# Eleven of the twelve low weight parts of the QKV stage made by VectorE, in a two-layer decoder step on eight cores

## The chip, the cores and the metric

The kernel runs on the 8 cores of one Trainium2 chip, each core with its own share of the tokens and its own program data, and with no exchange between cores. The metric is the device time of the slowest core in microseconds: 739.85 us, the median of 3 runs (739.22 to 748.24). Cores 0 to 3 lie on one die, cores 4 to 7 on the other.

## What is computed

One inference step of a decoder with two layers: layer 0 has latent attention, layer 1 a mixture of three dilated attention groups; each layer ends in a squared-ReLU MLP. The change lies in the projection `x @ w_qkv` of layer 1:

```python
def dil_prompt(x, w_qkv, w_o):
    qkv = (x @ w_qkv).reshape(B, S, len(DIL_GROUPS), 3, DIL_HEADS, DIL_HEAD_DIM)
    for gi, (window, dilation) in enumerate(DIL_GROUPS):
        q, k, v = qkv[:, :, gi, 0], qkv[:, :, gi, 1], qkv[:, :, gi, 2]
        parts.append(dilated_group_prompt(q, k, v, dilation, window // dilation, slopes))
    o = merge_groups(parts).astype(x.dtype).reshape(B, S, DIL_HEADS * DIL_HEAD_DIM)
    return o @ w_o, bufs

x = x + yp
x = x + sqrelu_ffn(rmsnorm(x, norm_ffn[layer]), ffn_w_up[layer], ffn_w_down[layer])
```

## The kernel before

Weights stream from HBM in chunks of 128 x 2048 numbers (1 MB) through three raw buffers, `wraw`. Most chunks are used at raised precision: ScalarE copies the chunk into a rounded high part (L1902, a 128x2048 copy), and a second engine subtracts high from raw and writes the low part. TensorE then makes three products for each 128x128 block: high times high (L487), high times low (L488) and low times high (L491). The helper `whole` records all three. High and low of a chunk stand in a slot of `whl`, and this stage has two slots, 0 and 1.

The QKV stage has nine parts in the order `QKV`: query, key of group 0, query, key of group 1, query, key of group 2, then the values of groups 0, 1 and 2. Below they are parts 0 to 8, and each has two chunks, so "3.0" is the first chunk of part 3. The query parts 0, 2 and 4 are multiplied as they lie in `wraw`, with no split (`linear_few`, L499). The key and value parts 1, 3, 5, 6, 7 and 8 are split: twelve chunks.

For a split chunk the order of work is this.

- SyncE issues the load (L1201) once the raw buffer is free. That is when the low part of the chunk three places earlier is made, or, for a query chunk, when TensorE is done with it. Its queue keeps the order of the program.
- ScalarE makes the high part when the load has landed and TensorE has finished the chunk two places earlier among the split ones, which held the same slot.
- The low part follows: before the change by GpSimd for the first chunk of each part (`split_w` of its block, four pieces of 128x512 at L2221) and by VectorE for the second (`chunk_lo`, one 128x2048 subtraction at L1644). The list `VECTOR_LOW` (L373) says which; `low_part` gives TensorE and SyncE the semaphore to wait on.
- TensorE waits for the low part before the chunk's first product (`w_begin`), makes two tiles of 128x260 (`key_tile`) and VectorE takes both out of PSUM (`take_part`, L1698 for queries, L1702 for keys and values). Four PSUM places are in rotation, so TensorE can run three tiles ahead of VectorE.

After the first chunk of the part that follows a key or value part, TensorE turns the finished part into rows (`key_rows`, L945 and L950) and makes a step for the decode sample (`sample_step`, L961 or L969). VectorE takes these in `take_rows` (L1712 to L1716) and `take_sample_step` (L1723 to L1746). The table `STEPS` sets this order for both engines. VectorE's queue keeps its order: the call of `chunk_lo` stands ahead of a `take_part`, and holds up what stands behind it until the high part is there.

Behind the stage come the attention of layer 1, its output projection and the last MLP, whose loads SyncE issues only when TensorE has summed the last tile of the QKV stage.

Of the kernel before, what the change touches and what calls it, by code (L numbers as in the profile page):

```python
# [74 lines left out]
def program(nc, io):  # L75
    with ExitStack() as ctx:
# [260 lines left out]
        QKV = [(0, 0), (0, 1), (1, 0), (1, 1), (2, 0), (2, 1), (0, 2), (1, 2), (2, 2)]  # L337
# [6 lines left out]
        FIRST_KEYS = min(p_ for p_, (gi, part_) in enumerate(QKV) if part_)  # L344
# [10 lines left out]
        OUT0 = 5 + H // 2  # L355
        MLP0 = OUT0 + 4
        QKV0 = MLP0 + 32
# [12 lines left out]
            BEFORE.append(same_slot[-1] if same_slot else OUT0 if slot in (2, 3) else -1)  # L370


        VECTOR_LOW = [OUT0 + 2, OUT0 + 3] + list(range(MLP0 + 5, QKV0, 2)) + [QKV0 + 2 * p_ + 1 for p_, (gi, part_) in enumerate(QKV) if part_]  # L373
        VECTOR_LOW += list(range(WIDE0, CHUNKS))

        def low_part(c):
            if c in VECTOR_LOW:
                return chunk_low_v, VECTOR_LOW.index(c) + 1
            return chunk_low, len([i for i in SPLIT if i <= c and i not in VECTOR_LOW])

# [947 lines left out]
        def _(dve):  # L1328
# [311 lines left out]
            def chunk_lo(c):  # L1640

                dve.wait_ge(chunk_high, SPLIT.index(c) + 1)
                for dst, src in KINDS[c](SLOT[c], c % WR):
                    ins = dve.tensor_tensor(dst(1), src, dst(0).bitcast(F32), ALU.subtract)  # L1644
                ins.then_inc(chunk_low_v, 1)
# [46 lines left out]
            def take_part(p_, c):  # L1692

                gi, part_ = QKV[p_]
                for f in (2 * c, 2 * c + 1):
                    u = z_take()
                    if part_ == 0:
                        free(dve.tensor_tensor(dq[:, gi, f, :], ps[:, 2 * u, 0:TS], rstd[:, OWN:OWN + TS], ALU.mult))  # L1698
                    else:
                        c0 = first_col(gi)  # L1700
                        out = dk[:, gi, f, :] if part_ == 1 else dvT[:, 1 - gi % 2, f, :]
                        free(dve.tensor_tensor(out, ps[:, 2 * u, 0:TK], rstd[:, c0:c0 + TK], ALU.mult))  # L1702

            def take_rows(p_):

                gi, part_ = QKV[p_]
                bank = lambda: 2 + tiles[0] % 2 if p_ == 8 else None
                for t in range(2):
                    if part_ == 1 and t not in kept_rows(gi):
                        continue  # L1710
                    u = z_take(bank())
                    free(dve.tensor_copy((natK if part_ == 1 else dv)[:, gi, t, :], ps[:, 2 * u, :]))  # L1712
                u = z_take(bank())
                if part_ == 2:
                    dve.tensor_copy(vS[:, gi, :], dvT[:, 1 - gi % 2, :, new_col(gi)])
                free(dve.tensor_copy(natS[:, gi, part_ - 1, :], ps[0:SC, 2 * u, :]))  # L1716
# [44 lines left out]

            for kind, p_, c in STEPS:
                if kind == "chunk":
                    if QKV0 + 2 * p_ + 1 in VECTOR_LOW and c == 0:
                        chunk_lo(QKV0 + 2 * p_ + 1)
                    if p_ == FIRST_KEYS and c == 0:
                        dve.wait_ge(state_in, 16 * 7)
                    take_part(p_, c)
                else:
                    take_rows(p_)  # L1770
                    take_sample_step(p_)
# [441 lines left out]
        def _(pool):  # L2213
# [10 lines left out]
            def to_split():  # L2224

                while chunks[0] < len(SPLIT) and SPLIT[chunks[0]] in VECTOR_LOW:
                    chunks[0] += 1
# [230 lines left out]
```

## Time and profile before

| | |
|---|---|
| median of the 3 runs | 739.85 us |
| the profiled execution, in all | 741.4 us |
| its span on the slowest core, core 1 | 739.6 us |
| PE / DVE / ACT / POOL busy on core 1 | 684.5 / 422.3 / 312.7 / 240.3 us |
| granted TensorE clock, mean on core 1 | 0.977 |

PE is TensorE, DVE is VectorE, ACT is ScalarE, POOL is GpSimd, SP is SyncE. All times of rows count from the start of the core's span. A granted clock of 1.00 is 2.4 GHz, one of 0.5 is 1.2 GHz. The profiled execution took 1.8 us more than its longest span and 1.55 us more than the median of the runs.

### The profile page before, as it was taken

How to read it: one execution, taken by the hardware profiler on the slowest of the kernel's cores; microseconds unless marked ns; L12 is line 12 of the kernel's file. 1: busy time of each engine (PE TensorE's matmuls, PEld its weight loads, DVE VectorE, ACT ScalarE, POOL GpSimd, SP SyncE). 2: the span in 40 equal slices, each digit the busy share in tenths (PEclk: the TensorE clock that was granted, in tenths of full speed). 3: DMA queues.
4: the chain of work that ended last, by engine and by line, in shares of the span. 5: the costliest groups of instructions: out<-in, count | busy, mean ns of one | idle time of the engine just before them, and what ended most of it. 6: DMA issues, size and time to landing. Idle time of an engine off the chain costs nothing.

```text
span 739.6 us, 11311 instructions; the slowest of 8 cores (725.7 to 739.6 us)
## 1 busy us (share of the span) xinstructions
PE 684.5 (93%) x4615; PEld 615.0 (83%) x4615; DVE 422.3 (57%) x670; ACT 312.7 (42%) x511; POOL 240.3 (32%) x207
## 2 busy tenths in 40 slices
PE   5789999997799999999999999987979988999996
PEld 5777777774569999999999999987979976888884
DVE  5586665563754765432354544354243765799983
ACT  5333455653614534422334343132131216797761
POOL 0671322304140899724356732032223200000000
PEclk9899999999799999999999999999998999999999
DMA  8502201045241469998576344056453539899940
GB/s 242 188 1 70 61 31 32 31 178 184 82 171 56 170 220 258 248 246 256 180 236 209 115 171 134 38 163 252 170 205 118 178 141 352 294 319 348 345 183 29
DMA packets 23678, 127.68 MB, mean 173 GB/s; under 512 B 3818, under 2 KB 4979, under 8 KB 11130
## 3 DMA queue, kind: packets, MB, share of 16 engines
q1 hardware_dynamic: 22858, 122.24, 50.6%
q0 software_dynamic: 768, 4.72, 1.9%
q8 instruction: 37, 0.61, 0.3%
q14 instruction: 15, 0.12, 0.1%
HBM read 123.19 MB, written 14.75 MB: 187 GB/s over the span
## 4 chain that ended last, share of the span: by engine, by line
PE 80%; DVE 8%; DMA 5%; ACT 3%; issue 2%; POOL 2%; another core or an unknown queue 0%; SPq 0%; DVEq 0%; ACTq 0%
PE ps L487 16%; PE ps L491 15%; PE ps L488 15%; PE ps L719 4%; PE ps L1105 4%; PE ps L1141 4%; DMA wraw<-in_w_qkv 4%; PE ps L499 2%; PE ps L733 2%; PE ps L765 2%; PE ps L1109 2%; PE ps L1146 2%; POOL whl L2221 2%; PE ps L701 1%; DMA xT<-in_xT 1%
## 5 line engine op out<-in xcount | busy, mean ns | idle before, releaser
L2221 POOL TENSOR_TENSOR whl<-wraw,whl 128x512 fp32r<-128x512 f32 (+3 forms) x109 | 126.4, 1192 | 189.0 <-ACT whl L1902 189.0
L1902 ACT ACTIVATE whl<-wraw 128x2048 fp32r<-128x2048 f32 (+3 forms) x69 | 75.3, 1135 | 107.8 <-PE ps L491 56.2
L487 PE MATMUL ps<-hA,whl 128*128 128x260 f32 (+2 forms) x328 | 100.0, 305 | 13.8 <-POOL whl L2221 8.2
L488 PE MATMUL ps<-hA,whl 128*128 128x260 f32 (+2 forms) x328 | 98.8, 302 | 0.0
L491 PE MATMUL ps<-hA,whl 128*128 128x260 f32 (+2 forms) x328 | 97.5, 302 | 0.0
L487 PEld LDWEIGHTS ps<-hA,whl 128*128 128x128 f32 x328 | 64.8, 198 | 14.7 <-POOL whl L2221 8.6
L488 PEld LDWEIGHTS ps<-hA,whl 128*128 128x128 f32 x328 | 64.8, 198 | 0.0
L491 PEld LDWEIGHTS ps<-hA,whl 128*128 128x128 f32 x328 | 64.1, 198 | 0.0
L2221 POOL TENSOR_TENSOR whlB<-wraw,whlB 128x512 fp32r<-128x512 f32 x36 | 48.7, 1386 | 42.4 <-ACT whlB L1902 42.4
L2221 POOL TENSOR_TENSOR uT<-tmp,uT 128x324 fp32r<-128x324 f32 x32 | 39.7, 1256 | 19.9 <-ACT uT L1918 19.9
L1918 ACT ACTIVATE uT<-tmp 128x324 fp32r<-128x324 f32 x32 | 15.2, 475 | 72.3 <-DVE tmp L1384 72.3
L1644 DVE TENSOR_TENSOR whl<-wraw,whl 128x2048 fp32r<-128x2048 f32 x15 | 36.2, 2411 | 16.3 <-ACT whl L1902 16.3
L1383 DVE TENSOR_SCALAR tmp<-ps 128x324 f32<-128x324 f32 x32 | 15.8, 494 | 48.0 <-PE ps L491 44.4
L487 PE MATMUL ps<-uT,whlB 128*128 128x324 f32 x128 | 39.8, 311 | 0.0
L487 PE MATMUL ps<-uT,whl 128*128 128x324 f32 x128 | 39.8, 311 | 0.0
L488 PE MATMUL ps<-uT,whl 128*128 128x324 f32 x128 | 39.8, 311 | 0.0
L491 PE MATMUL ps<-uT,whl 128*128 128x324 f32 x128 | 39.8, 311 | 0.0
L491 PE MATMUL ps<-uT,whlB 128*128 128x324 f32 x128 | 39.8, 311 | 0.0
L488 PE MATMUL ps<-uT,whlB 128*128 128x324 f32 x128 | 39.7, 310 | 0.0
L1902 ACT ACTIVATE whlB<-wraw 128x2048 fp32r<-128x2048 f32 x16 | 30.4, 1905 | 21.4 <-PE ps L491 21.4
L1388 DVE TENSOR_TENSOR ps<-ps,inverse 128x324 f32<-128x324 f32 x16 | 8.0, 502 | 54.9 <-PE ps L491 54.9
L719 PE MATMUL ps<-kh_rows,qh 96*64 96x256 f32 (+2 forms) x96 | 35.5, 492 | 0.8 <-issue 0.7
(353 smaller groups left out, 1755.9 us busy)
## 6 DMA issues: line engine op xcount, KB each, us to landing
wraw<-in_w_up SPq DMA_DIRECT2D x20, 1024.0 KB, 6.8
wraw<-in_w_down SPq DMA_DIRECT2D x20, 1024.0 KB, 8.2
wraw<-in_w_qkv SPq DMA_DIRECT2D x18, 1024.0 KB, 6.8
out_ds<-in_state SPq DMA_DIRECT2D x18, 512.0 KB, 10.0
tail_w<-in_w_up SPq DMA_DIRECT2D x6, 1024.0 KB, 9.4
tail_h<-in_w_up SPq DMA_DIRECT2D x6, 1024.0 KB, 13.3
tail_h<-in_w_down SPq DMA_DIRECT2D x6, 1024.0 KB, 11.2
tail_w<-in_w_down SPq DMA_DIRECT2D x6, 1024.0 KB, 10.3
```

The source lines that it names most:

```text
L487: pe.matmul(ps[:, 2 * u + a, 0:w], hi(k), rhs(k, 0)[:, c], start=first, stop=False)
L488: pe.matmul(ps[:, 2 * u + a, 0:w], hi(k), rhs(k, 1)[:, c], start=False, stop=False)
L491: ins = pe.matmul(ps[:, 2 * u + a, 0:w], lo(k), rhs(k, 0)[:, c], start=False, stop=last)
L499: ins = pe.matmul(ps[:, 2 * u, 0:TS], w(k), rhs(k), start=start and n == 0, stop=stop and n == len(ks) - 1)
L719: ins = pe.matmul(ps[0:nq, 2 * (n % 2) + a, 0:(t + 1) * P], qh[:, h % 4, q0:q0 + nq], kh[:, h % 4, 0:(t + 1) * P], start=True, stop=True)
L1105: pe.matmul(out, h1[:, f, hl, :], hi[:, k * 512:(k + 1) * 512], start=(f == hl == 0), stop=False)
L1141: pe.matmul(ps[:, 2 * a, :], uH[:, j % 2, 2 * part_ + k, hl, :], w[0][:, k, a * 512:(a + 1) * 512], start=(first and k == hl == 0), stop=F ...
L1383: free_link(dve.tensor_scalar(out, z, 0.0, None, ALU.max))
L1644: ins = dve.tensor_tensor(dst(1), src, dst(0).bitcast(F32), ALU.subtract)
L1902: ins = act.activation(dst(0), src, ACT.Copy)
L1918: act.activation(dst, src, ACT.Copy).then_inc(tile_high, 1)
L2221: ins = pool.tensor_tensor(dst[..., c], src[..., c], hi[..., c].bitcast(F32), ALU.subtract)
```

## The change

The list of chunks whose low part VectorE makes now holds both chunks of every key and value part except 1.0, which stays with GpSimd. In VectorE's program the call stands one step ahead: before the tiles of a chunk are taken, the low part of the next chunk is made, if it is in the list.

```diff
-        VECTOR_LOW = [...] + [QKV0 + 2 * p_ + 1 for p_, (gi, part_) in enumerate(QKV) if part_]
+        VECTOR_LOW = [...] + [QKV0 + 2 * p_ + c for p_, (gi, part_) in enumerate(QKV) for c in range(2) if part_ and p_ + c > FIRST_KEYS]
...
             for kind, p_, c in STEPS:
                 if kind == "chunk":
-                    if QKV0 + 2 * p_ + 1 in VECTOR_LOW and c == 0:
-                        chunk_lo(QKV0 + 2 * p_ + 1)
+                    if QKV0 + 2 * p_ + c + 1 in VECTOR_LOW:
+                        chunk_lo(QKV0 + 2 * p_ + c + 1)
```

VectorE, where it ends the sample step of part 1 (`sS`, `prodS`) and goes on to the tiles of query chunk 2.1 (`dq`) and key part 3:

```order
 L1724 TENSOR_REDUCE sS<-prodK 128x8
 L1725 TENSOR_TENSOR prodS<-dq,dk 128x4
+L1644 TENSOR_TENSOR whl<-wraw,whl 128x2048
 L1698 TENSOR_TENSOR dq<-ps,rstd 128x128 x2
 L1644 TENSOR_TENSOR whl<-wraw,whl 128x2048
```

The added row is the low part of 3.0, behind the whole sample step; the last row is the low part of 3.1, which was there before.

VectorE, from the end of the sample step of part 3 to the first value tiles (`dvT`) of part 6:

```order
 L1724 TENSOR_REDUCE sS<-prodK 128x8
 L1725 TENSOR_TENSOR prodS<-dq,dk 128x4
+L1644 TENSOR_TENSOR whl<-wraw,whl 128x2048
 L1698 TENSOR_TENSOR dq<-ps,rstd 128x128 x2
 L1644 TENSOR_TENSOR whl<-wraw,whl 128x2048
-L1702 TENSOR_TENSOR dk<-ps,rstd 128x260 x4
+L1702 TENSOR_TENSOR dk<-ps,rstd 128x260 x2
+L1644 TENSOR_TENSOR whl<-wraw,whl 128x2048
+L1702 TENSOR_TENSOR dk<-ps,rstd 128x260 x2
 L1644 TENSOR_TENSOR whl<-wraw,whl 128x2048
 L1702 TENSOR_TENSOR dvT<-ps,rstd 128x260 x2
```

The first added low part is that of 5.0; the second is that of 6.0, between the two pairs of tiles of part 5, and the four takes are split around it.

GpSimd, at the end of its program, from the last pieces of the first MLP on:

```order
 L2221 TENSOR_TENSOR uT<-tmp,uT 128x324 x2
 L2221 TENSOR_TENSOR whlB<-wraw,whlB 128x512 x4
-L2221 TENSOR_TENSOR whl<-wraw,whl 128x512 x28
+L2221 TENSOR_TENSOR whl<-wraw,whl 128x512 x8
 L76 UNCONDITIONAL_BRANCH
```

Twenty pieces, the low parts of 3.0, 5.0, 6.0, 7.0 and 8.0, are gone; the last chunk of the MLP and 1.0 remain. The instructions of the other three engines and their order stay; TensorE's and SyncE's waits for these five chunks go to VectorE's semaphore.

## Rows read from the trace of the kernel before

**Rows 1.** The page's chain that ended last, shares of the span by engine
```profile
PE 80%; DVE 8%; DMA 5%; ACT 3%; issue 2%; POOL 2%; another core or an unknown queue 0%; SPq 0%; DVEq 0%; ACTq 0%
```

**Rows 2.** The cores: span of each, its mean granted TensorE clock
```profile
core 0: 732.5 us, clock 0.971
core 1: 739.6 us, clock 0.977
core 2: 734.2 us, clock 0.967
...
core 4: 735.2 us, clock 0.972
...
core 6: 735.7 us, clock 0.972
```

**Rows 3.** PE's waits, 470 to 615 us, cores 1, 2, 4, 6: total, times, longest
```profile
PE ps L487 <- POOL whl L2221: 8.2, 2, 5.4
...
PE ps L487 <- POOL whl L2221: 2.4, 2, 1.8
...
PE ps L487 <- POOL whl L2221: 7.2, 2, 5.5
...
PE ps L487 <- POOL whl L2221: 6.4, 2, 3.5
```

**Rows 4.** Chain in order of time, core 1: start us, us, what
```profile
511.69 4.94 POOL whl L2221 x4
...
539.40 7.78 DMA wraw<-in_w_qkv
...
549.25 7.07 POOL whl L2221 x4
```

**Rows 5.** Timeline of PE: cores 1 (two) and 2 (two): start, us, [idle before]
```profile
516.68 0.39 PE L487 MATMUL ps<-hA,whl 128*128 128x260 f32 x1 [2.78 <-POOL whl L2221]
...
556.37 0.58 PE L487 MATMUL ps<-hA,whl 128*128 128x260 f32 x1 [5.44 <-POOL whl L2221]
...
517.25 0.39 PE L487 MATMUL ps<-hA,whl 128*128 128x260 f32 x1 [0.62 <-POOL whl L2221]
...
551.79 0.39 PE L487 MATMUL ps<-hA,whl 128*128 128x260 f32 x1 [1.81 <-POOL whl L2221]
```

**Rows 6.** Stretches, cores 1 (three), 2 (two): length, busy PE PEld DVE ACT POOL, PEclk
```profile
516.70:524.20 7.50, 7.50 (x50) 7.50 (x50) 2.50 (x2) 0.00 (x0) 0.00 (x0) 0.77 0.97 371
...
545.20:550.90 5.70, 5.70 (x48) 5.52 (x46) 0.85 (x2) 1.92 (x1) 1.65 (x2) 1.00 0.85 354
...
556.40:564.90 8.50, 8.50 (x50) 8.50 (x51) 0.43 (x1) 0.00 (x0) 0.00 (x0) 0.67 0.66 249
...
517.30:523.10 5.80, 5.80 (x48) 5.80 (x49) 2.63 (x2) 1.91 (x1) 0.00 (x0) 1.00 0.92 343
...
551.80:559.30 7.50, 7.50 (x50) 7.50 (x51) 2.72 (x2) 0.12 (x1) 0.00 (x0) 0.77 0.73 282
```

**Rows 7.** Timeline of DVE, core 1
```profile
511.80 1.18 DVE L1725 TENSOR_TENSOR prodS<-dq,dk 128x4 f32<-128x4 f32 x1
...
515.37 3.40 DVE L1644 TENSOR_TENSOR whl<-wraw,whl 128x2048 fp32r<-128x2048 f32 x1 [1.15 <-ACT whl L1902]
...
540.55 2.29 DVE L1644 TENSOR_TENSOR whl<-wraw,whl 128x2048 fp32r<-128x2048 f32 x1 [0.86 <-ACT whl L1902]
...
582.02 1.19 DVE L1733 TENSOR_TENSOR mS<-sS 128x8 f32<-128x8 f32 x1
...
585.94 0.17 DVE L1737 TENSOR_TENSOR mS<-mS,sN 128x8 f32<-128x8 f32 x1
```

**Rows 8.** Timeline of POOL, core 1: low part of 8.0
```profile
580.65 5.03 POOL L2221 TENSOR_TENSOR whl<-wraw,whl 128x512 fp32r<-128x512 f32 x4 [8.69 <-ACT whl L1902]
```

**Rows 9.** Timeline of core 2: DVE, then POOL
```profile
514.53 0.24 DVE L1725 TENSOR_TENSOR prodS<-dq,dk 128x4 f32<-128x4 f32 x1
...
546.74 5.00 POOL L2221 TENSOR_TENSOR whl<-wraw,whl 128x512 fp32r<-128x512 f32 x4 [11.46 <-ACT whl L1902]
```

More of the change, by code:

```diff
@@ L370, in program @@
             BEFORE.append(same_slot[-1] if same_slot else OUT0 if slot in (2, 3) else -1)
-        VECTOR_LOW = [OUT0 + 2, OUT0 + 3] + list(range(MLP0 + 5, QKV0, 2)) + [QKV0 + 2 * p_ + 1 for p_, (gi, part_) in enumerate(QKV) if part_]
+        VECTOR_LOW = [OUT0 + 2, OUT0 + 3] + list(range(MLP0 + 5, QKV0, 2)) + [QKV0 + 2 * p_ + c for p_, (gi, part_) in enumerate(QKV) for c in range(2) if part_ and p_ + c > FIRST_KEYS]
         VECTOR_LOW += list(range(WIDE0, CHUNKS))
```

## The prediction, made before the changed kernel ran

> **What bounds the kernel now.** I read the page's chain first: 80% of the chain that ended last is TensorE's own work and 2% GpSimd's [rows 1]. So a change pays only where TensorE stands still, and the list of cores says on which core that counts: core 1 ends last at 739.6 us, then 6, 4 and 2 [rows 2]. Next come TensorE's waits in the stretch of the QKV stage. It waits for GpSimd's low parts twice on each of these cores, 8.2 us in all on core 1, 7.2 on core 4, 6.4 on core 6 and 2.4 on core 2 [rows 3]. The timeline of TensorE places the two waits: at chunk 3.0 (2.78 us on core 1, 0.62 on core 2) and at chunk 6.0 (5.44 and 1.81) [rows 5]. GpSimd's other chunks, 5.0, 7.0 and 8.0, are ready before TensorE comes to them, as no wait stands there. In the chain the GpSimd pieces of 3.0 and 6.0 lie on the path of core 1, with 4.94 and 7.07 us; the 7.78 us transfer that 6.0 waited for is on it too, ahead of them [rows 4].
>
> A wait costs more than its length. A chunk takes 5.7 us at the full granted clock of 1.00. After the 5.44 us wait the same work on core 1 took 8.5 us at a mean of 0.67, after the 2.78 us wait 7.5 us at 0.77, and on core 2 after 1.81 us again 7.5 us at 0.77. After the 0.62 us wait on core 2 the clock stayed at 1.00, and the chunk took 5.8 [rows 6]. The levels are 1.2 and 2.4 GHz; TensorE stood still before each fall.
>
> **What the change removes and adds.** It removes five low parts from GpSimd, which were 4.94 to 7.07 us each where a row shows them [rows 4, 8, 9], and adds five subtractions of 128x2048 to VectorE. An undisturbed one takes 2.29 us; the longest that the rows show takes 3.40 [rows 7]. That one began at 515.37 while GpSimd was at work until 516.63 [rows 4]. With GpSimd idle I take 2.29 and keep 3.40 as the other end. ScalarE's work, TensorE's work and the number of transfers are unchanged. What decides is when VectorE comes to each low part, since its queue keeps its order.
>
> *Chunk 3.0.* The low part now stands behind the sample step of part 1. On core 1 the last operation of that step starts at 511.80 [rows 7]. It took 1.18 us with GpSimd busy; on core 2 the same operation took 0.24 [rows 9], and I take some 0.2. The high part was there by 511.69, when GpSimd began. So VectorE runs from about 512.0 to 514.3, TensorE starts at 514.35 instead of 516.68, and 2.33 us are gained. TensorE ended the chunk before at 516.68 - 2.78 = 513.90, so a wait of about 0.5 us stays. At that length the clock held on core 2, so the 7.5 us become 5.7: another 1.8. On core 2 the step ends at 514.77, the low part at 517.1 and TensorE starts at 517.15 instead of 517.25: 0.1 us, and no clock to win.
>
> *Chunk 5.0.* It stands in the same place behind the sample step of part 3, with the same query chunk on TensorE meanwhile. Before, GpSimd had it ready; now TensorE waits about 0.5 us, as at 3.0. That is a new wait on every core. I book no fall of the clock for it (core 2's 0.62 us), and 1.8 us as its upper bound.
>
> *Chunk 6.0.* VectorE has no sample step here. Its low part comes between the two pairs of tiles of part 5 and waits only for the high part. In the times of before, that is there when GpSimd starts, 549.25 on core 1 and 546.74 on core 2 [rows 4, 9], so the low part is ready at 551.55 and 549.05. TensorE is done with 5.1 at 556.37 - 5.44 = 550.93 and 551.79 - 1.81 = 549.98 [rows 5], both 0.5 us later by the new wait at 5.0. Core 1 then starts 6.0 at 551.6 and gains 4.77 us; core 2 starts it at 550.48 and gains 1.3. The clock has no long wait left to fall after: 8.5 - 5.7 = 2.8 us on core 1 and 7.5 - 5.7 = 1.8 on core 2. The tiles of 5.1 are queued behind this low part on VectorE; TensorE may run three tiles ahead and needs the low part anyway, so nothing waits for them.
>
> *Chunks 7.0 and 8.0.* Both come behind a step of the sample. Of 8.0 the trace shows GpSimd until 585.68 [rows 8] and TensorE without a wait. VectorE's step ends at 586.11, and its operations of 128x8 took 1.19 us beside GpSimd and 0.17 after it had ended [rows 7]. Without GpSimd the five from 582.02 on need about 1 us, so the low part of 8.0 ends near 583.0 + 2.3 = 585.3, earlier than GpSimd's. I book nothing. If they stay at 1.2 us, it ends at 588.4, some 2.5 us late; that is a rival. By the Trainium skill (SBUF — State Buffer, Who interferes with whom) a VectorE operation with two SBUF inputs contends with a GpSimd operation that reads SBUF, and the loser waits for the whole instruction; the trace agrees, with 1.19 against 0.17 us. Without that rule, the sum would be about 4 us worse at 8.0.
>
> *Transfers.* Each low part also frees a raw buffer for the load three chunks on. Those of 3.0, 6.0, 7.0 and 8.0 come earlier, that of 5.0 some 0.5 us behind the end of 4.1 instead of ahead of it; the load it frees is that of 6.1, whose high part waits for TensorE's work on 5.1 in any case. The load for 6.0 waits for TensorE to be done with 4.1, not for a low part, and keeps its 7.78 us. The loads of the last MLP wait for TensorE's last tile of this stage, so they move with it.
>
> **The sum.** Core 1: 2.33 + 1.8 + 4.77 + 2.8 = 11.7 us, to 727.9. Core 2: 0.1 + 1.3 + 1.8 = 3.2, to 731.0. Core 6 loses its 6.4 us of waits but for 0.5 at 3.0 and 0.5 at 5.0, to 730.3 even if no clock returns; core 4 its 7.2 but for about as much, to 729.0; core 0 ended at 732.5, and core 2's gain would put it at 729.3. So the slowest core becomes core 2, and the span falls from 739.6 to 731.0, by 8.6. The profiled execution took 741.4, 1.55 above the median of the runs; taken off that median, 739.85 - 8.6 = 731.3 us.
>
> **The rivals.**
>
> *The new short waits drop the clock.* If a wait of 0.5 us costs the clock at 5.0 and 3.0, core 2 loses up to 3.6 us of its gain and ends at 734.6 (median near 734.9). For it: the rows show no wait of exactly this kind at 5.0. Against it: core 2 kept its clock after 0.62 us [rows 6].
>
> *VectorE comes late to 8.0.* The small operations stay at 1.2 us, TensorE waits 2.5 us and the clock falls for 1.8: 731.3 + 4.3 = 735.6. Against it: the 0.17 us row.
>
> *The later stages give half back.* The cores would come to the last MLP closer together, and their loads may slow each other. With half of 8.6 lost, 735.6. Transfers are 5% of the chain [rows 1], so there is something to lose, but most of what follows is TensorE's own.
>
> *The low part on VectorE is no shorter: slower than before.* If the port and not the engine set the time, a low part would take VectorE what it takes GpSimd, near 5 us. For core 2, with a length x above 3.3: at 3.0 it loses (x - 2.4) + 1.8, at 5.0 (x - 1.8) + 1.8, at 6.0 it still gains 1.8 + 1.8, and from x = 3 on 8.0 is late by x - 3, with 1.8 of clock behind it. At x = 4.3 that is 3.7 + 4.3 - 3.6 + 3.1 = 7.5 us lost on its 734.2, core 2 at 741.7 and the median at 742.0. The turn, where core 2 passes the old 739.6, lies at x = 3.6, or at 4.2 if no clock is lost at 8.0; with the 3.40 of the longest row core 2 ends at 737.2. For it: that row [rows 7]. Against it: that low part overlapped GpSimd by 1.26 us, and 3.40 - 2.29 is 1.1. The Trainium skill (Perfetto Trace Analysis, Optimizing Scalar/DVE Operations) warns that GpSimd and VectorE share an SBUF read port, so that moving work between the two might not help. By that rule alone this rival would be the likely one; the trace has the same 128x2048 subtraction at 2.29 us on the one and 5.0 on the other, so the move itself shortens it.
>
> **How the numbers follow.** Forecast 0.64, with its own range of 727.5 to 733.5: the lower end if core 2 does not enter the stage so late in the timed runs, the upper if one of the two new waits costs the clock. The new waits cost both 0.11; VectorE late at 8.0 0.07; half given back 0.10; the low part no shorter 0.04; the rest (0.04) below 727.5. The range of 727.5 to 736.0 takes in all but the last two. Two per cent of this kernel is 14.8 us, about what a measurement of it can tell from no change: faster than 725.0 would need three times core 2's gain and gets 0.02, slower than 754.6 gets 0.01, within 2% gets 0.97.
>
> **What would show it.** In the changed kernel's trace: TensorE's waits for GpSimd in the stage are gone, and two or three waits of about 0.5 us on VectorE's low part stand at 3.0, 5.0 and at most 0.2 at 6.0; granted clock 1.00 over 6.0; low parts of 2.3 us, all of them; the small operations before 8.0 at 0.17 us; core 1 no longer last. I would be wrong if TensorE waits a microsecond or more at 5.0 or 8.0, if 6.0 still runs at 0.7 of the clock, or if the stage ends earlier and the span does not.

## The result and the profile after

The changed kernel takes 733.58 us (median), 6.27 us less than before. The ratio of its runs to those of before is 0.9913 (0.9890 to 0.9937). The forecast was 731.3, with a range of 727.5 to 736.0; the time lies inside, 2.3 us above the point. It also lies 0.08 us above the 727.5 to 733.5 that the forecast called its own, in the stretch that was set aside for rivals. The profiled execution took 733.73 us. Medians are over all runs, ratios and the mean spans below over the fast ones, which leaves out runs in which the cores of one die show a lower granted clock than the others or which took over 1.5% more than the kernel's fastest.

The page after: busy time by engine on the slowest core, the chain by engine, and the group of VectorE's low parts.

```profile
PE 690.1 (94%) x4615; PEld 615.9 (84%) x4615; DVE 425.7 (58%) x675; ACT 312.6 (43%) x511; POOL 212.3 (29%) x187
...
PE 86%; DVE 8%; ACT 2%; issue 2%; DMA 1%; SPq 0%; DVEq 0%; ACTq 0%
...
L1644 DVE TENSOR_TENSOR whl<-wraw,whl 128x2048 fp32r<-128x2048 f32 x20 | 45.8, 2289 | 17.6 <-ACT whl L1902 17.6
```

GpSimd has left the chain and TensorE has risen from 80 to 86% of it [rows 1]. The twenty low parts of VectorE take 2.29 us in the mean and none takes 2.30, so none is stretched.

The cores after: span, mean granted TensorE clock.

```profile
core 0: 731.8 us, clock 0.971
core 1: 728.7 us, clock 0.974
core 2: 725.2 us, clock 0.977
core 3: 728.4 us, clock 0.975
```

Core 1 fell from 739.6 to 728.7, core 2 from 734.2 to 725.2 [rows 2]; cores 4 to 7 end between 721.8 and 725.8. The last core is now core 0, which was fifth.

PE's waits from 470 to 600 us on core 0 after: total, times, longest.

```profile
PE ps L487 <- DVE dq L1698: 2.7, 1, 2.7
...
PE ps L487 <- DVE whl L1644: 0.7, 2, 0.3
```

No wait for GpSimd is left on any core [rows 3]. In its place stand two waits of a third of a microsecond, at 3.0 and at 5.0, on all cores (on core 6 the first is 0.85). The 2.7 us wait for `dq` is at 1.0. It stood there before as well, and no step of the prediction spoke of it.

Timeline of PE on core 0 after, the first products of 1.0, 3.0 and 5.0: start, us, [idle before].

```profile
494.04 0.36 PE L487 MATMUL ps<-hA,whl 128*128 128x260 f32 x1 [2.72 <-DVE dq L1698]
...
516.48 0.39 PE L487 MATMUL ps<-hA,whl 128*128 128x260 f32 x1 [0.33 <-DVE whl L1644]
...
537.97 0.39 PE L487 MATMUL ps<-hA,whl 128*128 128x260 f32 x1 [0.34 <-DVE whl L1644]
```

Stretches on core 0 after, over 1.0, 3.0 and 6.0: length, busy PE, PEld, DVE, ACT, POOL, PEclk, DMA share, GB/s.

```profile
494.00:501.30 7.30, 7.26 (x48) 7.29 (x49) 2.78 (x4) 1.92 (x1) 0.00 (x0) 0.77 0.97 243
...
516.40:522.30 5.90, 5.82 (x48) 5.82 (x49) 3.06 (x5) 1.53 (x1) 0.00 (x0) 1.00 0.65 225
...
549.60:555.60 6.00, 6.00 (x53) 6.00 (x52) 3.11 (x4) 1.97 (x2) 0.00 (x0) 1.00 0.61 193
```

Where core 1 ran 3.0 at 0.77 and 6.0 at 0.67 [rows 6], both now run at 1.00, and 6.0 follows 5.1 without a gap; its 48 products take 5.90 us on all eight cores. Only 1.0 runs at 0.77.

Timeline of DVE on core 0 after: the low parts of 3.0 and 6.0, then the sample step ahead of 8.0.

```profile
514.06 0.17 DVE L1725 TENSOR_TENSOR prodS<-dq,dk 128x4 f32<-128x4 f32 x1
514.14 2.28 DVE L1644 TENSOR_TENSOR whl<-wraw,whl 128x2048 fp32r<-128x2048 f32 x1
...
546.14 2.29 DVE L1644 TENSOR_TENSOR whl<-wraw,whl 128x2048 fp32r<-128x2048 f32 x1 [1.67 <-ACT whl L1902]
...
572.03 0.17 DVE L1733 TENSOR_TENSOR mS<-sS 128x8 f32<-128x8 f32 x1
...
572.84 0.17 DVE L1737 TENSOR_TENSOR mS<-mS,sN 128x8 f32<-128x8 f32 x1
572.93 2.28 DVE L1644 TENSOR_TENSOR whl<-wraw,whl 128x2048 fp32r<-128x2048 f32 x1
```

At 3.0 VectorE comes straight from the sample step, at 6.0 it had stood idle for 1.67 us, and ahead of 8.0 the small operations take 0.17 us where one took 1.19 [rows 7]. The low part of 8.0 is done at 575.21, before TensorE asks for it.

**A finer measure.** The time is that of the slowest of eight cores, and a core enters the stage at 473 to 493 us in the traces of all kernels, in another order in each execution. So below each kernel is also judged by its *stage length* on each core: from the second product of the norm sum in 0.0 (L535) to the first score product (L1017), as the trace of its profiled execution has them. On core 0 after these are 486.9 and 590.3, so 103.4 us. Before, the stage lasted 105.3 to 115.7 us, 109.4 in the mean of the cores; after, 103.2 to 104.7, 103.8 in the mean. The spread between the cores has nearly gone. What follows the stage took 141.7 us before and 143.0 after. A stage length comes from one execution alone. Beside it stands the *mean span*: the spans of all eight cores, averaged over the runs that the ratio takes. It was 730.9, 730.5 and 730.7 us for the kernel before in the three groups of experiments, and 725.7, 725.9 and 725.8 in the three measurements of the change, with standard errors of 0.3 to 0.5.

### The profile page after: what moved, and what is told of

It reads as the page before. It is cut to its first block, busy times and chain, and to the rows that moved or that the text cites. A ratio compares the mean times of both kernels' runs of the same rounds, so it can differ in the third digit from the quotient of the medians.

```text
span 731.8 us, 11296 instructions; the slowest of 8 cores (721.8 to 731.8 us)
## 1 busy us (share of the span) xinstructions
PE 690.1 (94%) x4615; PEld 615.9 (84%) x4615; DVE 425.7 (58%) x675; ACT 312.6 (43%) x511; POOL 212.3 (29%) x187
## 4 chain that ended last, share of the span: by engine, by line
PE 86%; DVE 8%; ACT 2%; issue 2%; DMA 1%; SPq 0%; DVEq 0%; ACTq 0%
PE ps L487 17%; PE ps L491 16%; PE ps L488 16%; PE ps L719 5%; PE ps L1105 4%; PE ps L1141 4%; PE ps L765 2%; PE ps L499 2%; PE ps L1109 2%; PE ps L733 2%; PE ps L1146 2%; PE ps L813 1%; PE ps L701 1%; DMA xT<-in_xT 1%; DVE rstd L1422 1%
## 5 line engine op out<-in xcount | busy, mean ns | idle before, releaser
L2221 POOL TENSOR_TENSOR whl<-wraw,whl 128x512 fp32r<-128x512 f32 (+3 forms) x89 | 99.3, 1147 | 121.4 <-ACT whl L1902 121.4
L487 PE MATMUL ps<-hA,whl 128*128 128x260 f32 (+2 forms) x328 | 98.2, 300 | 6.2 <-DVE ckvT L1435 2.8
L488 PE MATMUL ps<-hA,whl 128*128 128x260 f32 (+2 forms) x328 | 97.1, 297 | 0.0
L491 PE MATMUL ps<-hA,whl 128*128 128x260 f32 (+2 forms) x328 | 96.0, 297 | 0.0
L487 PEld LDWEIGHTS ps<-hA,whl 128*128 128x128 f32 x328 | 63.3, 193 | 7.2 <-issue 6.1
L488 PEld LDWEIGHTS ps<-hA,whl 128*128 128x128 f32 x328 | 63.2, 193 | 0.0
L491 PEld LDWEIGHTS ps<-hA,whl 128*128 128x128 f32 x328 | 62.4, 192 | 0.0
L1644 DVE TENSOR_TENSOR whl<-wraw,whl 128x2048 fp32r<-128x2048 f32 x20 | 45.8, 2289 | 17.6 <-ACT whl L1902 17.6
L719 PE MATMUL ps<-kh_rows,qh 96*64 96x256 f32 (+2 forms) x96 | 38.5, 526 | 0.4 <-ACT pr L2006 0.3
```

Of the source, the lines that this page charges most:

```text
L487: pe.matmul(ps[:, 2 * u + a, 0:w], hi(k), rhs(k, 0)[:, c], start=first, stop=False)
L488: pe.matmul(ps[:, 2 * u + a, 0:w], hi(k), rhs(k, 1)[:, c], start=False, stop=False)
L491: ins = pe.matmul(ps[:, 2 * u + a, 0:w], lo(k), rhs(k, 0)[:, c], start=False, stop=last)
L719: ins = pe.matmul(ps[0:nq, 2 * (n % 2) + a, 0:(t + 1) * P], qh[:, h % 4, q0:q0 + nq], kh[:, h % 4, 0:(t + 1) * P], start=True, stop=True)
L2221: ins = pool.tensor_tensor(dst[..., c], src[..., c], hi[..., c].bitcast(F32), ALU.subtract)
```

## The experiments

The first theory (A) is that of the prediction: the gain is made of two waits for GpSimd, at 3.0 and 6.0, and of the clock that falls behind them; moving 5.0, 7.0 and 8.0 is worth nothing. The rival (B) put the gain elsewhere: one of the two places alone, or GpSimd's absence in general. Times stand beside runs of the kernel before on the same chip (739.8 in the first group, 740.8 in the second, 739.8 in the third).

**Only 6.0 moved, only 3.0 and 6.0, all but 6.0.**

```diff
-... for c in range(2) if part_ and p_ + c > FIRST_KEYS]
+... for c in range(2) if part_ and (c or p_ == 6)]                            # only_six
+... for c in range(2) if part_ and (c or p_ in (3, 6))]                       # three_six
+... for c in range(2) if part_ and p_ + c > FIRST_KEYS and (p_, c) != (6, 0)] # not_six
```

> Of the five low parts only that of 6.0 goes to VectorE; 3.0, 5.0, 7.0 and 8.0 stay with GpSimd. The stage is measured on every core from TensorE's norm sum in the first query chunk (L535) to the first scores (L1017): 105.3 to 115.7 us before (mean 109.4), 103.2 to 104.7 after (mean 103.8). Theory A (two of the five moves carry the gain, 3.0 and 6.0): TensorE's wait at 6.0 is gone on all cores, the one at 3.0 stays as before (0 to 3.5 us, with a fall of the clock on some cores), no wait at 5.0; stage 104 to 108, mean near 105.5, time near 735.5. Rival B (every low part on GpSimd slows VectorE through the shared port, so each move carries about a fifth): stage mean near 108, time near 738.5.

> The low parts of 3.0 and 6.0 go to VectorE; 5.0, 7.0 and 8.0 stay with GpSimd. Theory A: the whole gain and a little more, since the new wait of 0.34 us at 5.0 is gone: stage mean near 103.5, TensorE's only wait for a low part is the 0.33 us at 3.0, time 733.0 plus or minus 1. Rival B: two fifths of the gain, stage mean near 107, time near 737.

> All five but 6.0 go to VectorE. Theory A: TensorE waits at 6.0 for GpSimd again, by 1.4 to 5 us, less 0.34 that 5.0 now takes ahead of it, and the clock falls behind the wait on most cores: stage mean near 107.5, time near 737. Rival B: four fifths of the gain stay, stage mean near 105, time near 735.

Only 6.0: 737.09 us, ratio 0.9988 (0.9958 to 1.0017), mean stage 105.6 us. PE's waits in its stage, cores 0 and 1, then the stretches of 3.0 on the same two cores:

```profile
PE ps L487 <- POOL whl L2221: 3.6, 1, 3.6
...
PE ps L487 <- POOL whl L2221: 1.5, 1, 1.5
...
512.00:520.30 8.30, 8.29 (x49) 8.29 (x50) 2.54 (x2) 0.00 (x0) 0.00 (x0) 0.67 0.96 313
...
509.00:514.80 5.80, 5.80 (x48) 5.80 (x49) 2.72 (x2) 0.20 (x1) 0.00 (x0) 1.00 0.95 346
```

The wait for GpSimd at 6.0 is gone (on three cores 0.3 to 0.7 us for VectorE's low part are left), that at 3.0 still costs core 0 its 3.6 us and 2.5 us of clock behind it; core 1 keeps its clock behind 1.5 us. 3.8 of the 5.6 us of the stage are won (109.4 - 105.6), and the mean span falls by 2.4 us, to 728.5. The ratio does not tell the time from that of the kernel before. In the profiled execution core 7, which enters the stage latest and still waits 2.8 us at 3.0, ends last, at 734.6 us.

3.0 and 6.0: 733.53 us, ratio 0.9922 (0.9882 to 0.9961), mean stage 102.9, mean span 725.0. That is the whole gain of the change, and the stage is 0.6 to 0.9 us shorter than in three executions of the change (103.8, 103.5 and 103.7, below), with no new wait at 5.0. So 5.0, 7.0 and 8.0 bring nothing, as theory A has it. A kernel with only 3.0 moved was not run.

All but 6.0: 739.5 us, ratio 0.9981 (0.9938 to 1.0023), mean stage 105.1. The stage is what B had expected (105) and not what A had (107.5); the time lies above both (A 737, B 735). PE's first product of 6.0 on cores 0 and 2, and the stretches behind it:

```profile
550.71 0.39 PE L487 MATMUL ps<-hA,whl 128*128 128x260 f32 x1 [1.32 <-POOL whl L2221]
...
552.06 0.39 PE L487 MATMUL ps<-hA,whl 128*128 128x260 f32 x1 [1.78 <-POOL whl L2221]
...
550.60:556.70 6.10, 5.99 (x50) 5.99 (x51) 2.72 (x2) 0.74 (x1) 0.06 (x1) 1.00 0.77 263
...
552.00:559.50 7.50, 7.44 (x49) 7.44 (x50) 2.72 (x2) 0.23 (x1) 0.01 (x1) 0.77 0.75 263
```

Seven cores wait 1.32 us and keep the clock, core 2 waits 1.78 and loses it. On the seven cores the load has landed in time: ScalarE begins the high part when TensorE ends 5.0 (1.92 us), GpSimd needs 5.01 more, and 5.1 lasts 5.9 us. That makes 1.0 of the 1.32; the rest lies in the starts and ends. Before, the wait at 6.0 was 1.8 to 5.5, as on all eight cores the load landed after the end of 5.0.

So in this execution the stage was only 1.3 to 1.7 us longer than in the change. The other runs say otherwise: the mean span, over seven of them, is 730.1 us, 0.8 below the kernel before, 4.3 above the change and 5.1 above `three_six` (standard errors 0.3 to 0.5). Against B, then, most of the gain is lost without 6.0. But 6.0 alone brought 2.4 us of mean span, the four others without it 0.8, and 3.0 and 6.0 together 5.9; why the two bring more together than the parts add up to is not shown.

**The wait at 6.0 filled.** The kernel before, with 16 products of 128x128 that nothing reads put between 5.1 and 6.0.

```diff
+                    if p_ == 6 and c == 0:
+                        keep_busy(16, 7)
                     slot = w_begin()
```

> The kernel before, in which TensorE makes 16 further products of 128x128 into an unused PSUM bank between 5.1 and 6.0 (about 1.8 us of work, whose result nobody reads), so that it works through most of the wait at 6.0. It measures the clock's part of the loss by itself. If the clock is what the wait costs beyond its length: on cores whose wait was about 2 us the clock stays at 1.00 through 6.0 and the chunk takes 5.8 us instead of 7.5, with the start of 6.0 where it was; on cores with a wait of 5 us some 3.6 remain and the clock falls as before. Stage mean shorter by 0.5 to 1.5, time 738 to 740. If the clock falls for another reason than TensorE standing still, 6.0 takes 7.5 as before and the time is 739.9.

It took 740.91 us, ratio 1.0007 (0.9969 to 1.0045). Timeline of PE on core 1 (the 16 products, L474, are 32 entries; lines behind the edit are numbered two higher) and the stretch behind:

```profile
546.01 3.73 PE L474 MATMUL ps<-ident,ones 128*128 128x128 f32 x32
549.50 0.37 PE L487 MATMUL ps<-hA,whl 128*128 128x260 f32 x1
...
549.50:555.50 6.00, 6.00 (x53) 6.00 (x52) 1.37 (x2) 0.00 (x0) 0.00 (x0) 1.00 0.81 336
```

6.0 took 5.99 to 6.00 us on all eight cores, against 7.5 to 8.7 on six of eight before. So the clock's share is the stand's and not GpSimd's. On core 0 a stand of 2.06 us was left behind the products, and the clock held there too. The products took 3.7 us, twice what was expected, where six cores had stood 1.8 to 2.9, so what the clock gave back went into them: the mean stage is 108.3 us against 109.4, the mean span 731.5 against 730.9, and the time gained nothing. The profiled execution, 749.03 us, is the longest of the ten; its core 6 entered the stage at 492.8 us.

**The change again, the low part ahead of the sample step, and 1.0 too.** In `between` VectorE makes the low parts of 3.0, 5.0, 7.0 and 8.0 ahead of the sample step instead of behind it. In `first_too` the list has 1.0 as well, and VectorE makes its low part inside the norm of the stage's input. `first_between` has both edits.

```diff
                     take_rows(p_)
+                    if QKV0 + 2 * (p_ + 2) in VECTOR_LOW:            # between
+                        chunk_lo(QKV0 + 2 * (p_ + 2))
                     take_sample_step(p_)
...
             mean_of(zq(u), D, tmp[:, 0, 0:TQ])
+            chunk_lo(QKV0 + 2 * FIRST_KEYS)                          # first_too
             refined(tmp[:, 0, 0:TQ], tmp[:, 1, 0:TQ], rstd[:, SC:L1])
```

> The changed kernel as it is, on the same chip as the next three: time 733.5 plus or minus 1, TensorE's waits for a low part 0.33 at 3.0 and 0.34 at 5.0, and its wait of 2.7 us at the start of 1.0 (for VectorE's take of the first query tiles) as in both kernels.

> The changed kernel with the low parts of 3.0, 5.0, 7.0 and 8.0 placed between the rows of the part before (copies of turned tiles) and its sample step, instead of behind the sample step. If the two waits of 0.33 and 0.34 us come from the sample step that stands ahead (some 1.6 us), they go to 0, except at 3.0 where the transfer is late; the stage mean falls from 103.8 to 103.2 and the time by 0.5 to 0.7, hardly clear of the scatter. If they come from the handing over or from VectorE's length of 2.3 us, they stay and the time is that of the changed kernel.

> The changed kernel with the last low part, 1.0, on VectorE as well, placed behind the mean and ahead of the refinement of the norm's root. In both kernels GpSimd makes it just then, and VectorE's chain of three small products, a copy and the take of the first query tiles runs beside it (1.45, 1.44 and 1.11 us where its first product took 0.51), and TensorE waits 2.7 us for that take. If that chain is stretched by GpSimd at its side, it takes some 2 us less and VectorE spends 2.3 us on the low part, of which 1.1 lie in a wait it has anyway: TensorE's wait falls from 2.7 to about 1.0 and the clock falls less often in 1.0 and 1.1; stage mean 101.5 to 102.5, time 731.0 to 732.5. If the chain is as long by itself, the low part comes on top: wait 4 to 5 us, time 735 to 736.

> Both edits of the two runs before this one together. If each does what it says: no wait for a low part, a wait of about 1.0 us at 1.0, stage mean near 101.5, time near 731. If the one of them gives nothing, the time of the other.

| | time, us | ratio to before | mean stage, us | mean span, us |
|---|---|---|---|---|
| after_again | 734.50 | 0.9921 (0.9883 to 0.9959) | 103.5 | 725.9 |
| between | 736.59 | 0.9927 (0.9893 to 0.9960) | 102.7 | 725.1 |
| first_too | 737.09 | 0.9957 (0.9924 to 0.9990) | 102.8 | 726.3 |
| first_between | 734.78 | 0.9914 (0.9882 to 0.9945) | 103.0 | 724.3 |

`between` takes away the waits at 3.0 and 5.0 but for 0.3 us on one core, and adds 0.2 to 0.3 at 6.0 on three; the stage is 0.8 us shorter, and the time cannot tell it. In `first_too` the wait for `dq` at 1.0 falls to 1.1 us on every core, and 1.0 then takes 5.8 to 6.0 us on all eight. That gain goes into new waits, here PE's in its stage on core 7:

```profile
PE ps L499 <- DMA wraw<-in_w_qkv: 3.7, 1, 3.7
PE ps L487 <- DVE whl L1644: 1.4, 3, 0.7
...
PE ps L487 <- DVE dq L1699: 1.1, 1, 1.1
```

TensorE comes to 2.0 before its load has landed, on five cores, 0.4 to 3.7 us. In `first_between` it waits 1.1 to 2.9 us for that load on seven cores, and 0.5 to 1.2 us for VectorE's low part of 1.1 or 3.0 on seven. So both kernels in which VectorE makes the low part of 1.0 missed their forecast of the stage (101.5 to 102.5 and 101.5) and of the time (731.0 to 732.5 and 731). No version is shown to be faster than the change; the mean span of `first_between`, 1.6 us lower over five runs, is a hint at most.

**The wait at 1.0 filled.** In the changed kernel 1.0 took 7.1 to 8.6 us on fifteen cores out of sixteen, and 5.81 on one. Whether the 2.7 us stand ahead of it is the reason was tried by itself.

```diff
                 if p_ == FIRST_KEYS and c == 0:
+                    keep_busy(10, 7)
                     pe.wait_ge(norm_low, DT * normed[0])
```

> The changed kernel, with 10 products of 128x128 that nothing reads put into TensorE's 2.7 us wait before chunk 1.0. Theory: the clock falls behind that stand, and on which core it falls is chance; filled for some 2.3 us, 1.0 takes 5.8 us at 1.00 on all cores (before the filling 7.1 to 8.6 on fifteen of sixteen cores, 5.81 on one), the stage lasts 101.8 to 102.3 us on the mean instead of 103.5 to 103.8, and the time is 731.5 to 732.5. Rival: the fall has to do with what else runs then and not with the stand; 1.0 stays at 7.1 us or more on most cores, the stage at 103.5 and the time at 733.5 to 734.5.

> The changed kernel as it is, beside the filled one. Both theories: waits of 0.33 to 0.35 us at 3.0 and 5.0, none at 6.0, 1.0 at 7.1 to 8.6 us on most cores, stage 103.4 to 103.8 us on the mean, time 733 to 735.

The filled kernel took 734.27 us, ratio 0.9923 (0.9893 to 0.9953); the change beside it 733.42, ratio 0.9918 (0.9891 to 0.9945), stage 103.7. With the filling the stand is 0.5 us, and 1.0 takes 5.80 to 5.82 us on all eight cores: the theory of the clock holds. The time does not follow. The stage is 101.9 us on cores 4 and 7, as expected, but 102.6 to 106.8 on the others, 103.3 in the mean (101.8 to 102.3 was expected, and 731.5 to 732.5 for the time); the mean span is 726.1 us against 725.8. Chain of core 0 of the filled kernel, in order of time (lines numbered one higher):

```profile
493.07 2.30 DVE whl L1645
495.38 0.02 issue
495.39 14.63 DMA wraw<-in_w_qkv
...
510.11 1.92 ACT whl L1903
512.03 0.02 issue
512.05 2.30 DVE whl L1645
```

The load for 3.0 starts when the low part of 1.1 frees its buffer, and here takes 14.63 us. That is long for a load (the page after has a median of 6.4 over the eighteen of the stage), but not for this one: it took 9.6 to 14.9 us in three executions of the change. It lands 26.3 us after the core's entry, on core 0 after it was 24.7; and TensorE, with the clock kept over chunk 1.0, is done with what stands ahead of 3.0 at 27.9 us instead of 29.3. So TensorE waits 2.80 us at 3.0, and the clock falls there. On cores 3, 5 and 6 TensorE waits 1.2 to 1.4 us for the load of 2.0. So what the clock at 1.0 gives back meets the loads at the start of the stage.

## Why the prediction was right, and where its size was off

*Chunk 3.0.* As forecast: low part behind the sample step, gap 0.33 us where 0.5 was booked, clock at 1.00. *Chunk 5.0.* As forecast: a new wait on every core, 0.34 us, with no fall of the clock behind it; leaving 5.0 with GpSimd (`three_six`) takes the wait away. *Chunk 6.0.* As forecast, with no residual wait where up to 0.2 was allowed; alone it brings 3.8 of the 5.6 us of the mean stage. *Chunks 7.0 and 8.0.* As forecast, nothing: `three_six` without them has the whole gain.

*Transfers.* The load for 6.0 was to keep its 7.78 us. It landed in 4.7 to 7.3 us in three executions of the change and in `not_six`, and in 5.8 to 8.0 where GpSimd makes the low part of 5.0; in `between`, where VectorE makes it earlier, it took 5.9 to 7.5 again. In the change this costs and gains nothing, as 6.0 waits for TensorE by then; in the profiled execution of `not_six` it left seven cores a wait of 1.32 us. The cause was not tried.

*The rivals.* The new waits do not drop the clock; VectorE is not late at 8.0. The low part is shorter on VectorE: 2.29 us against 5.0, each of the twenty. The Trainium skill (Perfetto Trace Analysis, Optimizing Scalar/DVE Operations) warns that work moved between the two engines may win nothing, as they share a port. Here the trace differs: with the other engine idle the same subtraction is 2.7 us shorter on VectorE. By the terms of the rival of a longer low part, 3.40 us would put core 2 at 739.0; its 737.2 leaves out the 1.8 us of clock at 8.0. That the later stages give half back is not borne out: they took 143.0, 142.7 and 142.3 us in three executions of the change against 141.7 before, but 141.5 in `three_six`, which has the whole gain, and 143.5 in `busy_six`, which has none. The mean span fell by 4.6 and 4.9 us in the two groups where both kernels ran, the stage by 5.9 and 5.7, so at most about one us went.

*The sum.* It was 8.6 us and came to 6.27. Three differences make that up: the span ended at 731.8 and not 731.0 (0.8); the profiled execution took 1.93 us more than its span and not 1.8 (0.13); and it lay 0.15 us above the median and not 1.55 (1.40). 8.6 - 0.8 - 0.13 - 1.40 = 6.27.

The 1.40 is the step "taken off that median": the forecast carried the profiled execution's distance from the median over to another kernel, where it was not there again. The change's medians beside the experiments, 734.50 and 733.42, agree with 733.58, so the forecast's point was too low. This was the larger error.

The 0.8 is the step "the slowest core becomes core 2". Core 2 was to need 731.0 - 488.9 - 140.0 = 102.1 us for the stage. That number was right for a core whose 1.0 runs at full clock, as core 2's did: core 3 of the change's second execution took 5.81 us for 1.0 and 101.9 us for the stage. Stretch of 1.0 on that core, columns as above:

```profile
484.60:490.40 5.80, 5.80 (x48) 5.80 (x49) 3.16 (x5) 0.71 (x1) 0.00 (x0) 1.00 1.06 394
```

But before, 1.0 kept the clock on cores 0 to 2 alone, after it on none, and the stand ahead of it is 2.7 us in both kernels. Core 2 itself needed 104.7 us after, with 8.54 us for 1.0 instead of 5.81. The prediction carried core 2's full clock over chunk 1.0 to the changed kernel without saying so, and that is where this step failed. Core 0 needed 103.4 us, of which 7.34 - 5.81 = 1.5 is the clock at 1.0. The rest is chance of the entry and of what follows: core 0 came in at 486.9, 2.0 earlier than core 2 had, and needed 141.5 afterwards, 1.5 more. -2.0 + 1.3 + 1.5 = 0.8. So the mechanism at 3.0, 5.0 and 6.0 was right; that the span came so near to 731.0 is in part luck, as it hung on which core enters last and how late.

## What to carry to other kernels

Here a stand of TensorE of two microseconds and more mostly cost another 1.3 to 2.8 us of granted clock behind it, so a change that turns such a wait into a third of a microsecond gains both. Read every wait of the stage for the clock behind it, those that the change leaves alone too, since the next slowest core may pay there. With eight cores of scattered entry times, compare the stage core by core, over more than one execution (`not_six` shows why), and forecast from the median itself, not from one execution's distance to it.

## What the runs showed of the hardware beyond expectation

The length of a stand alone does not tell whether the clock falls. At 6.0 it held behind 1.32 us on seven cores and fell behind 1.78 on the eighth (`not_six`); in the kernel before it held behind 2.90 and 2.02 us on two cores and fell behind 1.81 to 5.46 on the other six. Over the stands ahead of 3.0 and 6.0 in all twelve traces it held behind every one up to 1.52 us, fell behind four of the ten from 1.72 to 2.06, and behind twelve of the fourteen from 2.67 on. Behind the same 2.7 us at 1.0 it fell on 64 cores and held on 8, in nine executions of kernels before and after.

GpSimd's low part of 6.0 on core 1 of the kernel before, 7.07 us [rows 4], was a stretched one: VectorE's low part of 6.1 ran from 552.90 to 555.20, inside it. On core 0 of `not_six` the same took 5.01 us. Of the four pieces on core 1 the last took 3.35 us, the others 1.26 to 1.29, and it ended 1.1 us after VectorE's subtraction. The small VectorE operations beside 8.0 that took 1.19 to 1.22 us [rows 7] each ended within 0.03 us of the end of a GpSimd piece.
